# Triangular inverse in eleven steps over four array quarters, odd heads' chunks in swapped halves, state folded to 128x256

### What is the reference?

```python
def rwkv7_time_mix(p, ...):
    prev = jnp.pad(p, ((0, 0), (1, 0), (0, 0)))[:, :-1]
    p = p + (prev - p) * mu_shift
    r, k, v, wd, ad, gd = _split(p, RW_SPLITS)
    logw = -jax.nn.softplus(-(w0 + jnp.tanh(wd) @ w_up_decay)) - 0.5
    decay = jnp.exp(-jnp.exp(logw))
    a = jax.nn.sigmoid(a0 + ad @ w_up_a)
    g = jax.nn.sigmoid(gd) @ w_up_g
    kk = (k * k_k).reshape(B, T, RW_HEADS, HEAD_DIM)
    kk = kk / jnp.maximum(jnp.linalg.norm(kk, axis=-1, keepdims=True), 1e-12)
    k = k * (1.0 + (a - 1.0) * k_a)
    def step(S, inp):
        r_t, w_t, k_t, v_t, kk_t, a_t = inp
        sa = jnp.einsum('bhvk,bhk->bhv', S, -kk_t)
        S = (S * w_t[:, :, None, :] + sa[..., None] * (kk_t * a_t)[:, :, None, :]
             + v_t[..., None] * k_t[:, :, None, :])
        return S, jnp.einsum('bhvk,bhk->bhv', S, r_t)
    _, y = lax.scan(step, S0, ...)
    yn = group_norm(y) * gn_g + gn_b
    bonus = jnp.sum(rh * kh * r_k, axis=-1, keepdims=True) * vh
    return (yn + bonus) * g

def reference(x, c, ...):      # T = 2048, D = 1024, 8 RWKV heads and 8 FoX heads of 64
    u = rmsnorm(h, norm1_g) * (1.0 + scale1) + shift1
    p = u @ w_in
    y_rw = rwkv7_time_mix(p_rw, ...)
    y_fx = fox_attention(p_fx, ...)     # causal softmax with a forget gate
    h = h + gate1 * (jnp.concatenate([y_rw, y_fx], -1) @ w_o)
    u = rmsnorm(h, norm2_g) * (1.0 + scale2) + shift2
    h = h + gate2 * (jnp.square(jax.nn.relu(u @ w_mlp1)) @ w_mlp2)
    return rmsnorm(h, final_g)
```

### What does the change do?

The inverse runs in eleven steps h0 to h10: step n issues product t of step n-1 and product g of step n, matmul by matmul in turn. Product g now writes to the other half of the output partitions than it reads, so t and g together use all four quarters (rows by columns) of the array. ScalarE brings g back with two copies of half the partitions each. The chunks of odd heads are kept in swapped halves: chunk 0 of an odd head lies in partitions 64 to 127. So the products X (now V and K) and U of one chunk use two quarters, and the state, the negation and the copy of u are 128 partitions by 256 columns. The loads of the tile, the decay products, the gate and the last multiplication put the tokens in the swapped order and back. TURN is reordered.

```diff
+def turned_halves():
+    even, odd = slice(0, HD), slice(HD, P)
+    first, second = slice(0, C), slice(C, P)
+    return [(even, slice(0, P), slice(0, P)), (odd, second, first), (odd, first, second)]
...
+    held = lambda h, c: CHUNK[c ^ (h % 2)]
+    in_bank = lambda h, c: slice((c * WT + h // 2) * HD, (c * WT + h // 2 + 1) * HD)
+    of_chunk = lambda c: slice(c * WT * HD, (c + 1) * WT * HD)
+    by_pair = lambda a: a.rearrange("p (j n) -> p j n", j=WT)
...
-        xn, u = sb("r_xn", [P, W]), sb("r_u", [P, W])
-        st = sb("r_state", [P, 2, WT, P])
+        xn, u = sb("r_xn", [P, 2, WT, HD]), sb("r_u", [P, 2, WT, HD])
+        st = sb("r_state", [P, 2, WT, HD])
...
-        TURN = [("S0", 1), ("A1a", 2), ("S1", 1), ("A3c", 1), ("A3d", 1), ("A1c", 2), ("W2", 1), ("X0", 0), ("A3z", 1),
-                *side("La", "w0", "p0", "p1", "ad0"), *inv("g0", "g1"), ("U0", 0), *side("w1"),
-                ("A1b", 2), ("A1t", 2), *inv("t0", "t1"), ("D0", 0), *side("w2", "Nb"), ("A1u", 2), *side("p2", "p3"),
-                ("A1d", 2), *inv("g2", "g3"), ("A2a", 2), ("A2m", 2), *side("p4", "w3", "LW"), ("A2s", 2), ("A3x", 2),
-                ("X1", 0), *inv("t2", "t3"), ("U1", 0), ("A2f", 2), *side("ad1"), ("I0", 2), *inv("g4", "g5"),
-                ("A2k", 2), ("A3a", 2), *side("gq"), ("D1", 0), ("A2g", 2), *side("p5", "p6", "Ta"), *inv("t4", "t5"),
-                *side("p7", "Ea", "Lb", "Ca"), ("A2v", 2), ("Yv", 0), ("Yu", 0), ("A3e", 2), ("A3f", 2), *inv("g6", "g7"),
-                ("PL", 3), *side("Qa"), ("A2b", 2), ("OUT1", 0), *side("p8", "p9"), *inv("t6", "t7"), *side("ad2", "Tb"),
-                ("OUT2", 0), *inv("g8", "g9"), *side("ad3", "AL", "Cb", "p10", "v0", "p11", "p12"), *inv("t8", "t9"),
-                *side("v1", "Na"), ("OUT3", 0), *side("p13", "p14", "v2", "p15", "Eb", "Qb", "v3"),
-                *side(*(f"r{n}" for n in range(NROW)))]
+        TURN = [("S0", 1), ("A1a", 2), ("S1", 1), ("A3c", 1), ("A3d", 1), ("A1c", 2), ("W2", 1), ("V0", 0), ("K0", 0), ("A3z", 1),
+                *side("La", "w0", "p0", "p1", "ad0"), ("h0", 1), ("U0", 0), *side("w1"), ("A1b", 2), ("h1", 1), ("A1t", 2),
+                ("D0", 0), *side("w2", "Nb"), ("A1u", 2), *side("p2"), ("h2", 1), ("A1d", 2), ("A2a", 2), ("V1", 0),
+                *side("p3"), ("h3", 1), ("A2m", 2), *side("p4"), ("K1", 0), *side("w3", "LW"), ("A2s", 2), ("A3x", 2),
+                ("h4", 1), ("A2f", 2), ("U1", 0), *side("p5", "ad1"), ("I0", 2), ("h5", 1), ("A2k", 2), ("A3a", 2),
+                *side("gq"), ("D1", 0), ("A2g", 2), *side("p6"), ("h6", 1), *side("p7", "Ta", "Ea", "Lb", "Ca"),
+                ("A2v", 2), ("Yv", 0), ("Yu", 0), ("A3e", 2), ("h7", 1), ("A3f", 2), ("PL", 3), *side("Qa"), ("A2b", 2),
+                ("OUT1", 0), *side("p8", "p9"), ("h8", 1), *side("ad2", "Tb", "p10"), ("OUT2", 0), ("h9", 1),
+                *side("ad3", "AL", "Cb", "p11", "v0", "p12"), ("h10", 1), *side("v1", "Na"), ("OUT3", 0),
+                *side("p13", "p14", "v2", "p15", "Eb", "Qb", "v3"), *side(*(f"r{n}" for n in range(NROW)))]
...
                         for j in range(WT):
-                            zw = pe.matmul(bk[2][:, j * P:(j + 1) * P], wud[:, j * P:(j + 1) * P], th[:, :],
-                                           start=True, stop=True)
-                            za = pe.matmul(bk[3][:, j * P:(j + 1) * P], wua[LORA:P, j * P:(j + 1) * P],
-                                           pt[LORA:P, RT - 3, :], start=True, stop=True)
-                            if j == WT - 1:
-                                zw.then_inc(zw_done.sem, 1)
-                                za.then_inc(za_done.sem, 1)
+                            for c in range(2):
+                                for q in range(2):
+                                    h = slice((2 * j + q) * HD, (2 * j + q + 1) * HD)
+                                    at = slice(j * P + held(q, c).start, j * P + held(q, c).stop)
+                                    zw = pe.matmul(bk[2][CHUNK[q], at], wud[:, h], th[:, CHUNK[c]], start=True, stop=True)
+                                    za = pe.matmul(bk[3][CHUNK[q], at], wua[LORA:P, h], pt[LORA:P, RT - 3, CHUNK[c]],
+                                                   start=True, stop=True)
+                        zw.then_inc(zw_done.sem, 1)
+                        za.then_inc(za_done.sem, 1)
                     elif step == "A1d":
...
-                    elif step[0] == "g":
-                        n = int(step[1])
+                    elif step[0] == "h":
+                        n = int(step[1:])
                         if n < QN:
                             pe.wait_ge(w2_ready.sem, w2_ready.this(i, 1))
-                        else:
+                        elif n < NINV:
                             pe.wait_ge(tw_upd.sem, tw_upd.this(i, n + 1 - QN))
+                        if n:
+                            pe.wait_ge(gt_ready.sem, gt_ready.this(i, n))
                         for m in range(QH):
-                            h = n % QN * QH + m
-                            for c in CHUNK:
-                                mm = pe.matmul(bk[4 + n % QN][c, m * C:(m + 1) * C], sc[p][c, h, 0, :], tm[c, h, :],
-                                               start=True, stop=True)
-                        mm.then_inc(gt_done.sem, 1)
-                    elif step[0] == "t":
-                        n = int(step[1])
-                        pe.wait_ge(gt_ready.sem, gt_ready.this(i, n + 1))
-                        for m in range(QH):
-                            h = n % QN * QH + m
-                            for c in CHUNK:
-                                pair = (wm[p][c, h, :], gt[c, h, :])
-                                last = n // QN == LEVELS - 1
-                                mm = pe.matmul(bk[6 + n % QN][c, m * C:(m + 1) * C], pair[last], pair[not last],
-                                               start=True, stop=True)
-                        mm.then_inc(tgt_done.sem, 1)
+                            out = slice(m * C, (m + 1) * C)
+                            if n:
+                                h = (n - 1) % QN * QH + m
+                                for c in CHUNK:
+                                    pair = (wm[p][c, h, :], gt[c, h, :])
+                                    last = (n - 1) // QN == LEVELS - 1
+                                    t = pe.matmul(bk[6 + (n - 1) % QN][c, out], pair[last], pair[not last],
+                                                  start=True, stop=True)
+                                if m == QH - 1:
+                                    t.then_inc(tgt_done.sem, 1)
+                            if n < NINV:
+                                h = n % QN * QH + m
+                                for c, other in (CHUNK, CHUNK[::-1]):
+                                    g = pe.matmul(bk[4 + n % QN][other, out], sc[p][c, h, 0, :], tm[c, h, :],
+                                                  start=True, stop=True)
+                                if m == QH - 1:
+                                    g.then_inc(gt_done.sem, 1)
                 def back(step, i, p):
-                    c = int(step[1]) if step[0] in "XUD" else 0
-                    rows = slice(C * c, C * c + C)
-                    if step[0] == "X":
+                    c = int(step[1]) if step[0] in "VKUD" else 0
+                    if step[0] == "V":
                         if i == c == 0:
                             pe.wait_ge(init_done, 1)
                         pe.wait_ge(tw_upd.sem, tw_upd.this(i, NINV))
                         pe.wait_ge(dst_taken.sem, dst_taken.this(i, 1) if c else dst_taken.last(i, 2))
                         for h in range(NH):
-                            pe.matmul(bk[0][rows, h * HD:(h + 1) * HD], sc[p][rows, h, 2, :],
-                                      v_t[p][rows, h * HD:(h + 1) * HD], start=(h == 0), stop=False,
-                                      skip_group_check=True)
+                            at = held(h, c)
+                            mm = pe.matmul(bk[0][at, in_bank(h, c)], sc[p][at, h, 2, :], v_t[p][at, h * HD:(h + 1) * HD],
+                                           start=(h < 2), stop=False, skip_group_check=True)
+                        if c:
+                            mm.then_inc(av_done.sem, 1)
+                    elif step[0] == "K":
                         pe.wait_ge(st_ready.sem, st_ready.this(i, 1) if c else st_ready.last(i, 2))
-                        for j in range(WT):
-                            mm = pe.matmul(bk[0][rows, j * P:(j + 1) * P], kr[p][:, j, 0, rows], st[:, c, j, :],
-                                           start=False, stop=(j == WT - 1), skip_group_check=True)
+                        if c:
+                            pe.wait_ge(av_done.sem, av_done.this(i, 1))
+                        for h in range(NH):
+                            q, at = CHUNK[h % 2], held(h, c)
```

(131 more changed lines are left out.)

10 lines of the change are left out of this document (5 added, 5 removed).

### What does the profiler show before the change?

How to read it: one execution, slowest core, us unless ns; L and a number is a source line. 1 busy time by engine, 2 the same in 40 slices (tenths; PEclk the granted TensorE clock), 3 DMA queues, 4 the chain that set the end, 5 groups by cost and what they waited for, 6 DMA issues and landing times. The chain is left out here.

```text
span 1407.7 us, 34747 instructions; the slowest of 8 cores (1391.7 to 1407.7 us)
## 1 busy us (share of the span) xinstructions
PE 1264.8 (90%) x14387; PEld 1108.2 (79%) x14387; DVE 818.4 (58%) x1482; ACT 574.2 (41%) x1352; POOL 290.8 (21%) x336
## 2 busy tenths in 40 slices
PE   3399999996799999999999999999857897899997
PEld 2399999996588888888888887777636786799996
DVE  4644333211477777776666666676566884655554
ACT  1265455422444344443333333242215883454442
POOL 3522621000333333222211111220220420000000
PEclk9999999998899999997999999999888998899999
DMA  6587436511555544431644444423369983365550
GB/s 188 174 217 243 153 128 192 187 45 33 173 161 170 174 141 124 129 119 58 232 142 142 142 142 152 151 78 139 122 140 246 214 203 124 119 204 185 180 180 30
DMA packets 164003, 213.84 MB, mean 152 GB/s; under 512 B 10172, under 2 KB 134102, under 8 KB 162166
## 3 DMA queue, kind: packets, MB, share of 16 engines
q1 hardware_dynamic: 163846, 211.63, 49.9%
HBM read 163.53 MB, written 48.07 MB: 150 GB/s over the span
## 5 line engine op out<-in xcount | busy, mean ns | idle before, releaser
L512 PE MATMUL p_m<-p_uth,p_whi 128*128 128x256 f32 (+3 forms) x688 | 198.7, 289 | 13.6 <-DVE p_utl L620 13.1
L512 PE MATMUL p_m<-p_utl,p_whi 128*128 128x256 f32 (+3 forms) x688 | 197.7, 287 | 0.0
L512 PE MATMUL p_m<-p_uth,p_wlo 128*128 128x256 f32 (+3 forms) x688 | 197.4, 287 | 0.0
L1273 PE MATMUL r_b<-f_whi,f_uth 128*128 128x512 f32 x288 | 131.4, 456 | 16.8 <-DMA f_utl<-scratch_ul 12.3
L512 PEld LDWEIGHTS p_m<-p_uth,p_whi 128*128 128x128 f32 (+2 forms) x688 | 124.2, 181 | 16.1 <-DVE p_utl L620 13.2
L512 PEld LDWEIGHTS p_m<-p_uth,p_wlo 128*128 128x128 f32 (+2 forms) x688 | 124.3, 181 | 2.2
L512 PEld LDWEIGHTS p_m<-p_utl,p_whi 128*128 128x128 f32 (+2 forms) x688 | 124.2, 181 | 2.2
L1385 ACT COPY r_gt<-r_b 128x256 f32<-128x256 f32 x160 | 57.6, 377 | 149.2 <-PE r_b L1189 145.3
L1274 PE MATMUL r_b<-f_wlo,f_uth 128*128 128x512 f32 x288 | 116.3, 404 | 0.0
L1275 PE MATMUL r_b<-f_whi,f_utl 128*128 128x512 f32 x288 | 116.2, 404 | 0.0
L1189 PE MATMUL r_b<-r_tm,r_sc 64*64 64x64 f32 x2560 | 99.9, 224 | 13.8 <-DVE r_wm L1548 8.0
(11 more groups left out here) (310 smaller groups left out, 3037.7 us busy)
## 6 DMA issues: line engine op xcount, KB each, us to landing
m_raw<-in_w_mlp SPq DMA_DIRECT2D x32, 1024.0 KB, 6.1
f_uth<-scratch_uh SPq DMA_DIRECT2D x36, 512.0 KB, 5.2
f_utl<-scratch_ul SPq DMA_DIRECT2D x36, 512.0 KB, 5.8
r_adas<-in_w_ada SPq DMA_DIRECT2D x16, 1024.0 KB
adarow<-in_w_in SPq DMA_DIRECT2D x30, 512.0 KB, 6.7
scratch_prw<-p_stage SPq DMA_DIRECT2D x77, 128.0 KB, 2.1
p_xs<-in_x SPq DMA_DIRECT2D x8, 1024.0 KB, 6.7
scratch_uh<-p_uth SPq DMA_DIRECT2D x8, 1024.0 KB, 9.8
```

The lines of the kernel that those rows point to most:

```text
L512: mm = pe.matmul(out, w(wp, k), by_tile(up)[:, blocks, k, :], start=(k == 0 and a == 0), stop=(k == KT - 1 and a == 2), skip_group_check=True)
L1273: pe.matmul(fbk[:, :], uth[:, b, k, :], whi[:, k, :], start=(k == 0), stop=False)
```

### What were the times without the change?

| What | Value |
|---|---|
| time, median of 3 runs | 1408.96 us (1403.78 to 1409.55) |
| time of the profiled execution | 1410.68 us |
| its span, slowest core (core 4) | 1407.7 us; the 8 cores 1391.7 to 1407.7 |
| granted TensorE clock, by core | 0.953 to 0.966 |
| TensorE busy | 1264.8 us (90%), 14387 matmul records |
| VectorE busy | 818.4 us (58%) |
| ScalarE busy | 574.2 us (41%) |
| GpSimd busy | 290.8 us (21%) |

### What was expected?

TensorE was taken to set the mix stage's pace; 6.7 us a tile saved, 107 us over 16 tiles, less 28 us of new waits and 6 us in first and last tiles, gave 73 us: 1336 us, range 1306 to 1370.

### Did it help?

Change in run time: -0.7%.

The changed kernel takes 1398.70 us (median of 9 runs) against 1407.35 us for the kernel before (9 runs). The ratio is 0.993, 95% interval 0.9908 to 0.9951: faster by 0.7%, about 9 us, where 73 us were forecast. In some executions, whatever the kernel, the cores of one die show a lower clock and the time is longer, so from here on a time is the median of the other executions alone: 1398.68 us for the changed kernel, and for the kernel before 1408.38 us beside the first four experiments and 1409.81 us beside the last two.

The account below looks back on a forecast made before the run.

Parts of the forecast that it names:

- The time of the small matmuls: Mix stage, TensorE: 64x64 products cost 15, 29 or 58 ns on four, two or one quarters; 107 us saved over 16 tiles.
- the 6.7 us a tile: TensorE saving per mix tile: inverse 4.1 us, value product and the one with the inverse 1.8, state product 0.8.
- New waits for other engines: Mix stage: TensorE waits of 1.5 to 2 us a tile, 28 us, plus some 6 us in first and last tiles.
- the decay products level: Mix stage: the decay products were to stay level, adding nothing to the saving.
- the stretch before: Mix stage of the kernel before: TensorE sets the pace, busy 39.53 of 40 us at full clock.
- The doubled ScalarE copy: Each inverse copy becomes two of about 0.38 us: nearly 4 us more a tile on ScalarE, ahead of each next step.
- path to a slower kernel: Eleven meeting points each wait about 1 us for doubled copies: 11 us a tile against 6.7, some 1475 us; slower 0.04.

Follow-up runs that it names:

- the first four experiments: Changed kernel, less traffic: 1373.24 us; kernel before, less traffic: 1401.71; changed kernel, one ScalarE copy per inverse step: 1392.20; changed kernel, wide decay products: 1372.03.
- the last two: Changed kernel with wide decay products and projection input reloads cut to an eighth: 1347.26 us; changed kernel with wide decay products and one ScalarE copy: 1363.91 us.
- changed, both: Changed kernel with decay products in 8 matmuls of 128 columns and projection input reloads cut to an eighth from the fifth unit on: 1347.26 us, ratio 0.9555.

### Why was the prediction wrong?

The forecast was 1336 us; measured were 1398.70 us (before: 1407.35 us). The main cause is that TensorE ran out of its own instructions, 26 us in the stage, and lost 25 us more to a lower clock; the forecast had both at nothing.

The stage from the first tile's decay sum to the attention's first matmul, mean of the 8 cores in one profiled execution each, splits as follows. "Stops for issue" are idle times of TensorE for which the profile shows no other engine, and here they are waits for its own instructions. Clock loss is length times one minus the granted clock; "rest" is what is left, the work of TensorE at full clock.

| Kernel | Stage, us | stops for issue | other waits | clock loss | rest |
|---|---|---|---|---|---|
| before | 676.2 | 0.2 | 25.1 | 17.1 | 633.8 |
| changed | 663.5 | 25.9 | 58.0 | 42.0 | 537.6 |
| before, less traffic | 669.8 | 0.0 | 23.0 | 12.4 | 634.4 |
| changed, less traffic | 635.4 | 17.6 | 50.9 | 28.0 | 538.9 |
| changed, decay products wide | 632.9 | 4.3 | 58.8 | 27.9 | 541.9 |
| changed, both | 614.1 | 1.6 | 51.0 | 19.3 | 542.2 |
| changed, decay wide, one ScalarE copy | 629.4 | 6.5 | 53.8 | 27.2 | 541.9 |

"Less traffic" loads an eighth of the attention projection's inputs; "decay products wide" puts 8 matmuls a tile of 128 columns in place of 32 of 64x64. The rest hardly moves with either, so what these runs gained came out of waits and clock.

**The time of the small matmuls: near right.** The forecast took 15, 29 and 58 ns a record for four, two and one working quarters, and so 107 us less work; the rest fell by 96 us. In the changed kernel four records start every 0.06 us in an inverse step, and the value product of a chunk went from 1.14 to 0.68 us. Less 1.8 us of new waits, the 6.7 us a tile were to be 4.9 us; the later tiles show it once the decay products are wide and the traffic cut: 36.5 us from tile to tile before, with or without that traffic, and 31.6 us there. In the earlier tiles it was 36.9 against 33.3 us. The Trainium skill ("TensorEngine Tiling (Array Packing)", Theoretical Speedup) has a dimension of at most 64 gain up to two times. The trace agrees: 58, 29 and 15 ns, two times for each doubling of the quarters.

**New waits for other engines: right in size.** The forecast had 28 us and 6 more in the first and last tiles; they grew from 25.1 to 58.0 us, by 33.

**The supply of instructions: put at nothing, 26 us.** This is the step that failed. The forecast saw only waits for other engines, and called the decay products level because their TensorE time is (1.16 us a tile before and after, in tiles without a stop). It did not count their instructions, 64 matmul records a tile where there had been 16. TensorE stopped for its own instructions 25.9 us in the stage where it had been 0.2. The stops lie at borders of blocks of 256 of its instructions (every one of 114 on the 8 cores from 400 to 960 us), and the longer ones ended 1.2 to 1.8 us after a packet of 16.4 KB of its instruction queue had landed. With the decay products alone put back to 8 wide matmuls a tile the kernel took 1372.03 us in place of 1398.68. The stops fell from 25.9 to 4.3 us, and the clock's loss went from 42.0 to 27.9 us with them. The stage became 30.6 us shorter. The Trainium skill ("Runtime: NRT & Kernel Launch", Instruction fetch mechanics) has the program stream in in 16 KiB blocks of 256 instructions, the crossing "mostly hidden". The sizes agree with the trace; the hiding held before the change and failed after it, by up to 6.6 us at a time.

**The clock: put at nothing, 25 us.** The sum took every price at full clock, since the stretch before showed 1.00. With more stops in it the clock did not hold. In 400 to 960 us it fell 9.6 times a core (2.4 before) and stayed at the lower of its two levels 53 us a core (15 before). Of the 9.6 falls, 9.3 came during a stop of more than 0.8 us or within 3 us of its end. In 5.0 of these it was a stop for issue, in 4.3 a wait for another engine. Not every such stop brought a fall: there were 20.6 a core. One stop of 1.83 us was followed by 10 us at 0.51. The Trainium skill ("TensorE: Matmul & The Clock Gate", Part 1) has the array at 1.2 GHz after idleness and at 2.4 GHz after activity. The trace agrees on the two levels, 0.5 and 1.0 of full clock, and on idleness ahead of nearly every fall.

**Traffic as a cost of density: not considered.** With the reloads of the attention projection's inputs cut to an eighth, the kernel before went from 1408.38 to 1401.71 us. The changed one went from 1398.68 to 1373.24 us, and with wide decay products from 1372.03 to 1347.26 us. In the changed stage the cut took 8 us out of the stops for issue, 7 out of the other waits and 14 out of the clock's loss. With wide decay products it took 3, 8 and 9 us. The tile's own data, too, came late in the changed kernel: ScalarE of core 5 waited 31.7 us for them in 400 to 960 us, where the kernel before shows no such wait on that core. With the traffic cut alone it was 3.9 us, and 3.0 us with both edits. A shorter turn leaves less time for the same loads; that is argued, not shown by itself. For the change also made the tile's load five transfers in place of two, with rows of 256 bytes for the odd heads, and packets under 512 bytes went from 10172 to 28332. How much of the late data and late instructions is due to these small packets no run shows, as none put that load back.

**The doubled ScalarE copy: right to be small.** Putting one copy in place of two gave 1392.20 against 1398.68 us with the stops in place, and 1363.91 against 1372.03 with wide decay products. Both pairs have overlapping intervals, and the stage of the second is 3.5 us shorter. The forecast's path to a slower kernel, 1 us at each of eleven meeting points, did not occur: all waits for the copy of g are 5.5 us in 560.

The sum closes. The work fell by 96 us; the stops for issue took back 26, the other waits 33 and the clock 25 us, which leaves 12.7 us (676.2 to 663.5). In these two profiled executions the mean of the cores' spans fell by the same 12.7 us, and the slowest core's by 9.0 (1407.7 to 1398.7). Of the 25 us of clock, 14 went away with the stops for issue.

### What carries over to other kernels?

Packing small matmuls into all quarters cuts their time but not their instructions, so count instructions per microsecond as well as busy time, and look for "issue" stops at equal counts of instructions. Where two forms take the same TensorE time, take the one with fewer instructions: 8 wide matmuls in place of 32 small ones a tile made this kernel more than 20 us faster (1398.68 to 1372.03 us). Price a saving on a fully busy TensorE only with its new idle gaps and the clock that they cost.

### What was not expected of the hardware?

- TensorE can run out of program: stops of up to 6.6 us, at borders of 256 instructions, at 0.2 us a core before the change and 23.4 us after it (400 to 960 us).
- A block of instructions that is late costs more than its transfer: the packet took 1.0 us (median), and TensorE went on only 1.2 to 1.8 us after it had landed.
- A stop of 1.8 us was followed by 10 us at half the clock (core 5, 750 to 762 us), though TensorE was busy through nearly all of them.
